# Twenty products of a tile of ones ahead of TensorE's first real work

### What is the reference?

```python
def reference(x, w_in, conv_w, ...):
    h = rmsnorm(x, norm_pre_g[l])
    proj = h @ w_in[l]
    u_c, z_c, q, k, v, z_a, g = split_cols(proj)
    y_c = conv_branch(u_c, z_c, ...)      # a, b = split(u); a * sigmoid(b)
    ...
    o = diff_attention(q, k, v, lam, lambda_init, subln_g[l])
    y_a = (o * jax.nn.silu(z_a)) @ w_attn_proj[l]
    gates = jax.nn.sigmoid(g.reshape(B, S, N_BRANCH, D_MODEL))
    mixed = gates[:, :, 0] * y_c + gates[:, :, 1] * y_a
    out = mixed @ w_out[l]
    x = x + rmsnorm(out, norm_post_g[l])
```

### What was edited?

Ahead of the first stage TensorE waits for the tile of ones (`const_set` at 1), and multiplies it with itself twenty times into 128 columns of bank 7. Nothing reads the product; the sum of squares later starts that bank afresh. `ones` is a float32 tile of 128 by 128.

```diff
 EARLY_ROWS = 8
+
+
+IDLE_PRODUCTS = 20
+FIRST_FREE = BANKS - 1
...
             return w_hi[slot][:, cols], w_lo[slot][:, cols]
 
+
+        pe.wait_ge(const_set, 1)
+        for _ in range(IDLE_PRODUCTS):
+            nc.tensor.matmul(banks[:, FIRST_FREE, 0:P], ones[:, :], ones[:, :], start=True, stop=True)
+
         outs = [claim(("a", c))[:, 0:OWN_T] for c in range(CT)]
         for j in range(CHUNKS):
```

### What did one profiled run look like?

How to read it: one execution, slowest core, us unless ns; L and a number is a source line. 1 busy time by engine, 2 the same in 40 slices (tenths; PEclk the granted TensorE clock), 3 DMA queues, 4 the chain that set the end, 5 groups by cost and what they waited for, 6 DMA issues and landing times.

```text
span 417.7 us, 5342 instructions; the slowest of 8 cores (413.0 to 417.7 us)
## 1 busy us (share of the span) xinstructions
PE 395.4 (95%) x2007; PEld 333.2 (80%) x2007; DVE 280.6 (67%) x469; ACT 196.5 (47%) x298; POOL 63.1 (15%) x109
## 2 busy tenths in 40 slices
PE   2999999999999989999999999999899999898994
PEld 2999987888887878888888888888688788687783
DVE  2888978999999629647142253187268998987242
ACT  4847846626666552183243342022034985965120
POOL 0020103502105300300120100200110121422000
PEclk9999999999999999999999999999999999999999
DMA  7989936566888694100663503000200510592111
GB/s 184 324 274 332 329 118 182 170 193 186 263 276 269 206 309 141 48 0 2 199 233 123 177 0 102 25 2 0 100 2 13 163 78 10 192 290 71 45 50 50
DMA packets 17969, 59.85 MB, mean 143 GB/s; under 512 B 1932, under 2 KB 2584, under 8 KB 17688
## 3 DMA queue, kind: packets, MB, share of 16 engines
q1 hardware_dynamic: 17224, 58.21, 42.6%
q10 hardware_dynamic: 720, 1.30, 1.3%
HBM read 55.31 MB, written 4.20 MB: 142 GB/s over the span
## 4 chain that ended last, share of the span: by engine, by line
PE 75%; DVE 8%; DMA 7%; issue 5%; ACT 3%; SPq 1%; DVEq 0%; POOLq 0%; POOL 0%; ACTq 0%
PE banks L1690 46%; PE banks L1793 16%; PE banks L1719 4%; PE banks L1905 3%; PE banks L1763 3%; DMA x_raw<-x_cols 2%; PE banks L1925 2%; DVE scores L1308 2%; DMA conv_back<-conv_spill 2%; DMA w_raw<-w_early 2%; DVE conv_out L1217 2%; DMA own_all<-own_first 1%; DVE w_lo L1136 1%; DVE probs L1338 1%; DVE late_lo L1136 1%
## 5 line engine op out<-in xcount | busy, mean ns | idle before, releaser
L1690 PE MATMUL banks<-kv_hi,x_parts 128*128 128x512 f32 x320 | 98.8, 390 | 0.0
L1690 PEld LDWEIGHTS banks<-kv_hi,x_parts 128*128 128x128 f32 x320 | 59.8, 188 | 12.2
L1690 PE MATMUL banks<-kv_lo,x_parts 128*128 128x512 f32 x160 | 62.3, 389 | 0.0
L1793 PE MATMUL banks<-x_parts,kv_hi 128*128 128x512 f32 x192 | 59.5, 391 | 0.0
L1217 DVE SCALAR_TENSOR_TENSOR conv_out<-conv_in,small,conv_out 128x256 f32<-128x256 f32 x120 | 49.0, 477 | 0.0
L1136 DVE TENSOR_TENSOR w_lo<-w_raw,w_hi 128x1024 fp32r<-128x1024 f32 x36 | 43.2, 1219 | 7.1 <-ACT w_hi L728 6.9
L728 ACT CAST w_hi<-w_raw 128x1024 fp32r<-128x1024 f32 x35 | 36.4, 1047 | 23.0 <-DMA w_raw<-w_early 22.9
L1793 PEld LDWEIGHTS banks<-x_parts,kv_hi 128*128 128x128 f32 x192 | 35.7, 188 | 7.5
L1690 PE MATMUL banks<-w_hi,own_hi 128*128 128x512 f32 x96 | 38.2, 398 | 0.7 <-DVE w_lo L1136 0.6
L1690 PE MATMUL banks<-w_hi,own_lo 128*128 128x512 f32 x96 | 37.8, 394 | 0.0
L1690 PE MATMUL banks<-w_lo,own_hi 128*128 128x512 f32 x96 | 37.8, 394 | 0.0
(11 more groups left out here) (180 smaller groups left out, 714.5 us busy)
## 6 DMA issues: line engine op xcount, KB each, us to landing
w_raw<-w_early SPq DMA_DIRECT2D x35, 512.0 KB, 6.8
x_raw<-x_cols SPq DMA_DIRECT2D x16, 512.0 KB, 4.6
late_raw<-w_late SPq DMA_DIRECT2D x12, 512.0 KB, 4.6
kv_raw<-w_early SPq DMA_DIRECT2D x8, 512.0 KB, 15.4
rows_early<-x_rows SPq DMA_DIRECT2D x8, 512.0 KB, 6.1
rows_late<-x_rows SPq DMA_DIRECT2D x8, 512.0 KB, 5.1
b_raw<-w_early SPq DMA_DIRECT2D x4, 512.0 KB, 16.1
gate_spill<-gate_piece SPq DMA_DIRECT2D x4, 512.0 KB, 5.5
```

The lines of the kernel that those rows point to most:

```text
L1690: done = nc.tensor.matmul(out, a, w, start=first and part == 0, stop=last and part == 2)
L1793: done = nc.tensor.matmul(out.rearrange("p (a b n) -> p a b n", a=2, b=2), w[:, k, cols], x, start=k == 0 and part == 0, stop=k == KD - 1 ...
```

### How long did it take before?

| what | value |
|---|---|
| time, median of 3 runs | 421.05 us (419.37 to 421.18) |
| the profiled execution's own time | 419.51 us |
| its span, slowest core (core 5) | 417.7 us |
| spans of the 8 cores | 413.0 to 417.7 us |
| TensorE busy | 395.4 us (95% of the span) |
| VectorE, ScalarE, GpSimd busy | 280.6, 196.5, 63.1 us |
| granted TensorE clock, mean of core 5 | 0.998 |
| chain that ended last, by engine | PE 75%, DVE 8%, DMA 7%, issue 5%, ACT 3% |

### Did it help?

About level: a run takes 0.39% less time than it did.

With the twenty products the kernel takes 418.75 us (418.23 to 419.48), the kernel before beside it 420.53 us. The ratio is 0.9961, interval 0.9948 to 0.9975: 1.6 us faster (1.05 to 2.2 us), reckoned from the ratio. The profiled execution of after took 418.6 us; its slowest core is core 4, that of before was core 5.

A forecast was written before the change was run, and what follows sets the result against it. The prediction took TensorE, carrying 95% of the span, to bound the kernel, with weight-chunk data limiting the faster first stage. It carried 0.65 us of at most 2.3 through: 421.05 - 0.65 = 420.4 us, between 418.6 and 421.6 us.

The forecast's parts named there:

- At most 2.3 us can be won at the start: First stage on TensorE: first 16 matmuls would take 2.34 us instead of 4.39, plus 0.2 us in the third group.
- The products fit into the idle time and end near 8.0 us: TensorE's idle start: 40 records, 18 at twice the price, the other 22 in 2.6 us, ending as operands arrive; no cost.
- The faster start meets its data: First stage: high parts of second and third weight chunks are ready at 13.07 and 16.63 us; TensorE has no say.
- The stage ends 0.65 us earlier: First stage: third chunk can start near 16.75 us instead of 17.42, fourth follows at full speed; about 0.65 us, not 2.3.
- The shift is carried through to the end of the kernel: After the first stage: waits stay on TensorE to 62 us, most later loads await its progress; whole 0.65 us carried.
- The rival: Kernel start: products take 9.6 us from 1.0, real work starts at 10.6 us; 423.4 us; slower by over 0.5%: 0.06.
- The time of 420.4 us: Whole kernel: 421.05 - 0.65 = 420.4 us, between 418.6 and 421.6 us; within 0.5% had a chance of 0.77.

### Why was the prediction right in direction, and too small in size?

The main cause: TensorE is at its higher clock level when the first operands come. In the kernel before, its first 16 matmuls of 316 columns took 285 and then 264 ns each on the slowest core, the 1.2 GHz level; with twenty products ahead the first ones run at 145 to 155 ns, the 2.4 GHz level, on all eight cores. With that the last core leaves the first stage (96 such matmuls, in four chunks of weights) at 24.3 us and not at 25.4, and the kernel is 1.6 us faster (1.05 to 2.2). With six products, which run at the lower level, end at 3.9 us and are followed by an idle TensorE, the matmuls are slow as before and the time is that of before (ratio 0.9996). In every profiled execution the operands come early, at about 6 us, on four cores and late, at 8 to 9 us, on the other four. With twelve products the four early cores stay at 145 ns or reach it within eight matmuls, behind pauses of at most 0.7 us; the four late ones pause for 2.9 to 3.3 us, their granted clock falls to 0.50, and the time is that of before (1.0016). With twenty-four, which leave no pause above 0.9 us and let all cores begin near 9 us, a gain is back (0.9974, 0.9951 to 0.9998). Holding TensorE back without products, to 8.1 to 9.1 us, brought a loss (1.0039): the late cores ended as before (spans of 417.5 us in the mean of the profiled execution, before 417.3), the held ones later, for a reason that is only in part known. The Trainium skill says in TensorE: Matmul & The Clock Gate, section "What's actually happening": "the default state is throttled, and activity releases the throttle." The traces agree: 264 ns at first, 145 ns after some work.

Point by point:

- *At most 2.3 us can be won at the start, the price of the lower level.* Right in kind: on the slowest core the second eight matmuls fell from 2.11 to 1.16 us. On the core that left the stage last before (core 7), the first 24 took 6.1 us, 2.6 us more than at 145 ns.
- *The products fit into the idle time and end near 8.0 us.* Right where it counts: they end between 7.70 and 7.98 us, and the late cores start at 8.6 to 8.7 us. But the prediction was worked out on one core, a late one. On the early cores operands were there at 6.1 us, and the products hold them back to 7.5 to 7.7 us. They still leave the stage at 22.1 to 22.8 us, and none of them is the slowest, though one ends only 0.3 us before it (416.5 and 416.8 us).
- *The faster start meets its data, as the high parts of the weight chunks come no sooner.* Right: all eight cores now wait for the high part of the second chunk, 0.2 to 1.1 us.
- *The stage ends 0.65 us earlier.* This is the term that was too small. It was worked out on core 5 of one execution, where the third chunk was to begin at 16.75 us instead of 17.42. With the products it began at 16.85 to 17.3 us on the late cores, somewhat later than forecast; but before it had begun at 17.4 to 18.5 us on them, and core 5 was the first. Two other late cores began 0.6 to 0.7 us after it and their clock rose later, so that the third eight matmuls took 1.7 to 1.8 us there, against 1.36 on core 5, and they left the stage at 25.2 and 25.4 us. The measured shift is 0.85 us in the mean of the late cores and 1.1 us on the last. The last core to leave the stage need not be the slowest in the end: before, core 5 was the slowest and had left at 24.4 us; with six and twelve products and with TensorE held to 6.6 us the slowest had left at 25.1 to 25.5 us. In the kernels that start at the lower clock (before, six and twelve products, TensorE held without products to 6.6 us) the last core leaves the stage at 25.4 to 25.8 us, and at 25.3 with the hold to 9.1 us; in those with twenty and twenty-four products at 24.3 and 24.4: 1.2 us less in the mean.
- *The shift is carried through to the end of the kernel.* Right: nothing later takes it up. In the mean of the late cores it was 1.3 us at the first matmul of the attention scores and 1.45 us in the span. With forty products the last core left the stage 1.4 us later than before, and the kernel was 2.9 us slower (1.4 to 4.3). On the late cores the span gained 0.6 us more than the stage's end, and the waits for loads between 60 and 160 us fell by as much, from 1.3 to 0.7 us. Those waits vary from one profiled execution to the next (0.45 to 1.35 us in the mean of the late cores, in kernels that start at the lower clock), so that this part is not shown to come from the change. What the measured 1.6 us has beyond the 1.1 to 1.2 us of the stage stays open; the interval (1.05 to 2.2) allows that it is chance.
- *The rival: the products run at the lower level throughout, and the clock falls in the pause behind them.* It didn't with twenty, where the pause was at most about 1 us. With twelve it did, on the late cores. The danger was real, and the count of twenty avoids it.
- *The time of 420.4 us, 0.65 us below before.* The forecast stood on 421.05 us, the median of three runs; over ten runs the kernel before took 420.53 us, so 0.5 us of the 1.65 us between forecast and result lies there, and the rest in the size of the gain. The measured 418.75 us is only 0.15 us above the lower end of the stated range, which held it with some luck.

### What carries over to other kernels?

Where TensorE idles at the start until its data come, work without use that lasts until then can raise its clock for nothing; it must reach nearly to the first real matmul, since with twelve products the gain was lost in a pause of three microseconds, and on the cores that finish last it must not reach past it, since with forty products, which held the first real matmul back to 11.6 to 12.8 us, the kernel was 2.9 us slower. Work the gain out on the core that finishes last and by the data that its next stage waits for, not by the difference of the two matmul rates. On eight cores look at all of them: here one core of each neighbouring pair started 2.5 us after the other, and before the change that late half set the end.

### What did the runs show of the hardware that was not expected?

The granted clock of the profile can be blind at the start. Core 7 of the kernel before ran 16 matmuls from 8.9 to 13.2 us, in this line:

```profile
8.90:13.20 4.30, 4.30 (x16) 1.00 0.98 292
```

It reads 1.00, though the matmuls took 280 and then 264 ns each, about as long as those that with six products ran at a granted 0.50 (296 and then 264 ns). Until the first change that the trace records, the duration of a matmul is the better witness. The Trainium skill has a caveat for this in TensorE: Matmul & The Clock Gate, section "Seeing it yourself": events of this clock in traces have been observed to be unreliable; this reading agrees with that.

The clock also falls in mid-kernel on some cores. On core 4 of the kernel before, TensorE was busy for 0.63 us of the stretch from 296 to 298 us, and then the granted clock fell:

```profile
296.00:298.00 2.00, 0.63 (x4) 1.00 0.62 240
298.00:300.00 2.00, 1.76 (x5) 0.65 0.06 23
300.00:302.00 2.00, 2.00 (x7) 0.50 0.00 0
302.00:304.00 2.00, 2.00 (x10) 0.99 0.00 0
```

Its first eight score matmuls took 3.4 us, on core 5 2.1 us. Core 5 had the same pauses (0.94 us idle, 0.63 us busy, 0.95 us idle), and its granted clock stayed at 1.00; what decides is not shown. In that execution two cores of eight were hit, none of them the slowest; after, one of eight; in the other kernels one to four, by the time of their first eight. With twenty-four products the two slowest cores were both hit (3.25 and 3.4 us for the first eight). A hit costs a core 0.8 to 1.6 us, as much as the change is worth, so the spans of two single executions are a weak measure of it.
